# A decoder trunk on eight cores: attention probabilities transposed by DMA in four of eight passes

**Profiler page.** One profiled execution on the slowest core, in us unless ns is written; L12 is line 12 of the kernel. 1 busy time (PEld: TensorE's weight loads), 2 busy tenths in 40 slices (PEclk: granted clock), 3 DMA queues, 4 the chain that ended last, 5 costly groups with the idle time before them and its releaser, 6 DMA issues.

```text
span 2676.7 us, 57121 instructions; the slowest of 8 cores (2670.9 to 2676.7 us)
## 1 busy us (share of the span) xinstructions
PE 2540.0 (95%) x18693; PEld 1493.7 (56%) x19028; DVE 1749.2 (65%) x4904; ACT 1061.3 (40%) x2339; POOL 383.7 (14%) x718
## 2 busy tenths in 40 slices
PE   6999999999999999999999999999999989999994
PEld 3656556555565555555555444465555555555552
DVE  2556541878657786577865877766765777677645
ACT  1444320544325443154431544244441543354434
POOL 2111011111111111111111111111111212111110
PEclk9999999999999999999999999999999999999997
DMA  9656477777677666766667876876666989966673
GB/s 171 121 106 115 76 126 126 127 127 122 108 124 111 108 101 104 127 112 108 103 108 125 133 118 114 154 124 106 106 108 114 165 146 154 161 107 107 100 142 119
DMA packets 116158, 323.49 MB, mean 121 GB/s; under 512 B 12576, under 2 KB 42016, under 8 KB 115744
## 3 DMA queue, kind: packets, MB, share of 16 engines
q0 software_dynamic: 105888, 299.35, 68.9%
q1 hardware_dynamic: 9984, 20.47, 2.3%
HBM read 610.69 MB, written 8.39 MB: 231 GB/s over the span
## 4 chain that ended last, share of the span: by engine, by line
PE 80%; DVE 10%; issue 5%; DMA 3%; ACT 2%; DVEq 0%; POOL 0%; ACTq 0%; POOLq 0%
PE psum L498 50%; PE psum L531 19%; DMA arena<-wA 2%; PE psum L600 2%; PE psum L585 2%; PE psum L574 2%; PE psum L544 2%; DVE arena L840 1%; DVE arena L871 1%; PE psum L508 1%; PE psum L559 1%; DVE arena L974 1%; DVE arena L968 1%; DVE arena L883 1%; DVE arena L891 0%
## 5 line engine op out<-in xcount | busy, mean ns | idle before, releaser
L498 PE MATMUL psum<-arena 128*128 128x128 bf16 (+4 forms) x10873 | 1678.7, 309 | 60.8 <-DVE arena L996 15.2
L498 PEld LDWEIGHTS psum<-arena 128*128 128x128 bf16 x11120 | 908.8, 98 | 741.5 <-issue 74.6
L531 PE MATMUL psum<-arena 128*128 128x512 bf16 (+3 forms) x3515 | 528.7, 309 | 6.7 <-DMA arena<-wO 2.0
L871 DVE CUSTOM_DVE_ANT_0 arena<-psum,arena 128x256 f32<-128x256 f32 x608 | 269.9, 481 | 273.5 <-PE psum L574 272.2
L531 PEld LDWEIGHTS psum<-arena 128*128 128x128 bf16 x3584 | 295.3, 98 | 235.2 <-issue 8.3
L760 ACT ACTIVATE arena<-arena 128x257 f32<-128x257 f32 x608 | 302.9, 501 | 166.2 <-DVE arena L871 165.5
L1089 POOL DMA_DIRECT2D arena<-wA x272 | 144.9, 533 | 1160.7 <-PE psum L498 982.9
L1074 DVE SCALAR_TENSOR_TENSOR arena<-psum,arena 128x640 f32<-128x640 f32 (+3 forms) x128 | 101.2, 791 | 210.0 <-PE psum L531 209.2
L883 DVE TENSOR_SCALAR arena<-arena 128x256 bf16<-128x256 f32 x608 | 188.3, 351 | 69.2 <-DVE arena L878 54.0
L713 ACT ACTIVATE arena<-arena 128x640 f32<-128x640 f32 (+3 forms) x128 | 112.6, 890 | 287.7 <-DVE arena L986 287.7
L695 ACT ACTIVATE arena<-psum 128x640 f32<-128x640 f32 (+3 forms) x128 | 86.4, 675 | 306.7 <-PE psum L498 301.3
(11 more groups left out here) (85 smaller groups left out, 1996.2 us busy)
## 6 DMA issues: line engine op xcount, KB each, us to landing
arena<-wA POOLq DMA_DIRECT2D x272, 512.0 KB, 6.4
arena<-wG POOLq DMA_DIRECT2D x128, 512.0 KB, 6.3
arena<-wO POOLq DMA_DIRECT2D x128, 512.0 KB, 6.3
arena<-wE POOLq DMA_DIRECT2D x128, 64.0 KB, 6.1
arena<-xT SPq DMA_DIRECT2D x4, 1536.0 KB, 14.1
arena<-xT SPq DMA_DIRECT2D x4, 1280.0 KB, 8.6
outT<-arena SPq DMA_DIRECT2D x16, 320.0 KB, 2.4
arena<-wP POOLq DMA_DIRECT2D x32, 128.0 KB, 6.5
```

Of the source, the lines that this page charges most:

```text
L498: mm = pe.matmul(out[:, c:d], lhsT=W[:, dc, :], rhs=xh(p, dc, a + c, a + d), start=(dc == 0), stop=(dc == DC - 1))
L531: mm = pe.matmul(out[:, a:b], lhsT=W[:, c, :], rhs=ab(p, c)[:, a:b], start=(k == 0), stop=(k == DC - 1))
L871: dve.tensor_tensor_reduce(out=SC[:, k, hd, 0:256], in0=score_bank[:, hd * 256:hd * 256 + 256], in1=pair[:, hd, :], scale=-0.125, scalar=S ...
```

**Old kernel.**

| what | value |
|---|---|
| time, median of 3 runs | 2679.65 us |
| the profiled execution | 2678.28 us |
| its span on the slowest core | 2676.7 us |
| TensorE (PE) busy | 2540.0 us, 95% |
| VectorE (DVE) busy | 1749.2 us, 65% |
| ScalarE (ACT) busy | 1061.3 us, 40% |
| GpSimd (POOL) busy | 383.7 us, 14% |
| chain that ended last | PE 80%, DVE 10%, issue 5%, DMA 3%, ACT 2% |
| DMA queue of the weights (q0) | 299.35 MB, 68.9% of 16 engines' span |
| DMA queue of SyncE (q1) | 20.47 MB, 2.3% |

**Task.**

```python
def hybrid_layer(x, p_i, w_in, b_in, w_out, ...):          # four layers, one after the other
    h = jnp.einsum('bsd,dc->bsc', x, w_in) + b_in          # D_MODEL 2048
    q, k, v, g_attn, u_pool, g_pool = jnp.split(h, SPLIT_POINTS, axis=-1)
    a = banded_sink_attention(q, k, v, sinks, bias_hqk, valid) * jax.nn.silu(g_attn)
    b = multiscale_pool(u_pool, w_pool, pool_scale) * jax.nn.silu(g_pool)
    mix = jnp.einsum('bsc,cd->bsd', jnp.concatenate([a, b], axis=-1), w_out)
    ple = jax.nn.sigmoid(jnp.einsum('bsd,de->bse', x, w_gate_ple)) * jnp.einsum('bsp,pd->bsd', p_i, w_ple)
    return layer_norm(DEEPNORM_ALPHA * x + mix + ple, ln_gain, ln_bias)

def banded_sink_attention(q, k, v, sinks, bias_hqk, valid):  # 16 heads of 64, blocks of 128 queries
    ...
    scores = jnp.einsum('bnqhgd,bnkhd->bnhgqk', qb, kb) * scale + bias_hqk   # 256 keys a block
    m = jnp.maximum(jnp.max(scores, axis=-1, keepdims=True), s_sink)
    e = jnp.exp(scores - m)
    probs = e / (jnp.sum(e, axis=-1, keepdims=True) + jnp.exp(s_sink - m))
    out = jnp.einsum('bnhgqk,bnkhd->bnqhgd', probs, vb)
```

**Change tried.** In the passes with five blocks from layer 1 on (`cross`: 1A, 1B, 2B and 3B), the four transposes on TensorE and the copy on ScalarE are replaced by one DMA transpose, issued by SyncE, from the probabilities (128 x 512, bf16) to the place that PV reads. Probabilities and turned probabilities have three places there instead of two, and PV comes four slots behind the scores instead of three. The PSUM bank of the turns is then free: in all passes other than the two of layer 0, the PLE products and most pool maps leave the ring and share a spare place with the sums for the layer norm. Those sums come in slots 19, 24 and 30 instead of 25, 29 and 33, in all passes.

```diff
+        self.cross = self.nb == 5 and l > 0
+        self.ringed = not self.cross and self.nb > 4
+        self.deep = 3 if self.cross else 2
...
-            self.slots[25 + 4 * k].part.append(k)
+            at = (19, 24, 30)[k]
+            self.slots[at].part.append(k)
...
-            (self.slots[at + 3].value if at + 3 <= last else self.late).append(n)
+            to = at + (4 if self.cross else 3)
+            (self.slots[to].value if to <= last else self.late).append(n)
...
-    spare_bank = psum_t[:, 4:6, :].rearrange("p a b -> p (a b)")
+    spare_banks = [psum_t[:, 5 - k:7 - k, :].rearrange("p a b -> p (a b)") for k in range(2)]
...
-            if s.kind == "g":
+            if s.kind == "g" and p.ringed:
                 through.append((p, "e", s.idx))
-            through += [(p, "map", jb) for jb in s.map if jb < 7]
+            through += [(p, "map", jb) for jb in s.map if jb == 6 or p.ringed and jb < 7]
...
+    def prob_tile(p, n):
+        k = n % p.deep
+        return PR[:, k] if k < 2 else A.view(rab + 21504, [2, 256], BF16)
...
+    def values_through(p, n):
+        if n >= p.deep:
+            return value_mm[p, n - p.deep]
+        return value_mm[last_sub(prev(p))] if prev(p) is not None else None
...
+        def free_spare(p, user):
+            users = spare_users(p)
+            n = users.index(user)
+            kind, k = users[n - 1]
...
+            elif kind == "e":
+                pe.wait_ge(*ple_sum[p, k])
+            elif kind == "map":
+                pe.wait_ge(*b_out[p, k])
+            else:
+                pe.wait_ge(*root_step[prev(p), k, 1])
...
-                for n in s.turn:
-                    turns(p, n)
+                if not p.cross:
+                    for n in s.turn:
+                        turns(p, n)
...
+        def turn(p, n):
+            sp.wait_ge(*prob_out[p, n, 1])
+            if values_through(p, n) is not None:
+                sp.wait_ge(*values_through(p, n))
+            sp.dma_start_transpose(out=turned_tile(p, n).rearrange("p a (b c) -> p (a b) c", b=2),
+                                   in_=prob_tile(p, n).rearrange("p a b -> p (a b)")).then_inc(*turn_in[n % 3].up())
...
+            if p.cross:
+                for n in range(len(p.subs)):
+                    turn(p, n)
```

More of the change, by code:

```diff
@@ L149, in __init__ @@
         for k in range(3):
-            self.slots[25 + 4 * k].part.append(k)
+            at = (19, 24, 30)[k]
+            self.slots[at].part.append(k)
             for i in range(4):
-                self.slots[25 + 4 * k + i].root += [(k, 4 * i + m) for m in range(4) if 4 * i + m < NROOT]
+                self.slots[at + i].root += [(k, 4 * i + m) for m in range(4) if 4 * i + m < NROOT]
         self.late = []
@@ L361, in bank @@
     def bank(key):
-        return ring(through_no[key] % 2) if key in through_no else spare_bank
+        return ring(through_no[key] % 2) if key in through_no else spare_banks[1 if key[0].ringed else 0]
     def sig(name, keys):
@@ L373, in build_program @@
     sub_no = {k: i for i, k in enumerate(of_subs)}
+    crossed = [(p, n) for p, n in of_subs if p.cross]
+    straight = [(p, n) for p, n in of_subs if not p.cross]
     two_heads = [(p, n, hd) for p, n in of_subs for hd in range(2)]
@@ L391, in build_program @@
     score_mm = sig("score_mm", of_subs)
-    turn_mm = sig("turn_mm", of_subs)
+    turn_mm = sig("turn_mm", straight)
     value_mm = sig("value_mm", of_subs)
@@ L403, in build_program @@
     prob_exp = sig("prob_exp", two_heads)
-    turn_out = sig("turn_out", of_subs)
+    turn_out = sig("turn_out", straight)
     row_sq = sig("row_sq", [(p, d) for p, d in rows if p is not final])
@@ L441, in build_program @@
     vb_in = [Landing(nc, stack, "in_vb%d" % l) for l in range(L)]
+    turn_in = [Landing(nc, stack, "in_turn%d" % k) for k in range(3)]
     out_done = Landing(nc, stack, "out")
@@ L446, in last_sub, with turned, turned_tile, spare_users @@
         return p, len(p.subs) - 1
+    def turned(key):
+        if not key[0].cross:
+            return turn_out[key]
+        k = key[1] % 3
+        return turn_in[k].nth(1 + [x for x in crossed if x[1] % 3 == k].index(key))
+    def prob_tile(p, n):
+        k = n % p.deep
+        return PR[:, k] if k < 2 else A.view(rab + 21504, [2, 256], BF16)
+    def turned_tile(p, n):
+        k = n % p.deep
+        return PTT[:, k] if k < 2 else A.view(rab + 20480, [2, 256], BF16)
+    def values_through(p, n):
+        if n >= p.deep:
+            return value_mm[p, n - p.deep]
+        return value_mm[last_sub(prev(p))] if prev(p) is not None else None
+    def spare_users(p):
+        order = []
+        for s in p.slots:
+            order += [("e", s.idx)] if s.kind == "g" and not p.ringed else []
+            order += [("map", jb) for jb in s.map if jb == 7 or jb < 6 and not p.ringed]
+            order += [("sum", k) for k in s.part if prev(p) is not None and k < len(stat_parts(prev(p)))]
+        return order
     def sub_before(p, n, k=1):
@@ L532, in out_chunk @@
             mm.then_inc(*chunk_mm.up(key))
+        def free_spare(p, user):
+            users = spare_users(p)
+            n = users.index(user)
+            kind, k = users[n - 1]
+            if n == 0:
+                if no[p]:
+                    pe.wait_ge(*b_out[prev(p), 7])
+                    if not prev(p).cross:
+                        pe.wait_ge(*turn_out[last_sub(prev(p))])
+            elif kind == "e":
[4 more added lines that the diff above has]
+                pe.wait_ge(*root_step[prev(p), k, 1])
         def ple(p, d):
@@ L539, in ple @@
             pe.wait_ge(*we_in[n % 2].nth(n // 2 + 1))
-            free_bank(key)
+            if p.ringed:
+                free_bank(key)
+            else:
+                free_spare(p, ("e", d))
             W = WE[:, n % 2, :].rearrange("p (a b) -> p a b", a=2)
@@ L555, in pool_map @@
             else:
-                pe.wait_ge(*score_in[last_sub(p) + (1,)])
+                free_spare(p, ("map", jb))
+                if p.ringed:
+                    pe.wait_ge(*score_in[last_sub(p) + (1,)])
             for kc in range(2):
@@ L577, in turns @@
         def turns(p, n):
-            P = PR[:, sub_no[p, n] % 2]
+            P = prob_tile(p, n)
             pe.wait_ge(*prob_out[p, n, 1])
-            if sub_before(p, n) is not None:
-                pe.wait_ge(*turn_out[sub_before(p, n)])
+            if n:
+                pe.wait_ge(*turn_out[p, n - 1])
+            elif prev(p) is not None:
+                pe.wait_ge(*b_out[prev(p), 7])
             for hd in range(2):
@@ L589, in values @@
             j, i = p.subs[n]
-            PT = PTT[:, sub_no[p, n] % 2]
+            PT = turned_tile(p, n)
             if n == 0:
@@ L594, in values @@
                     pe.wait_ge(*carry[prev(p), "v"])
-            pe.wait_ge(*turn_out[p, n])
+            pe.wait_ge(*turned((p, n)))
             if sub_before(p, n) is not None:
@@ L606, in stats @@
             if d == 0:
-                pe.wait_ge(*turn_out[last_sub(final)])
+                pe.wait_ge(*b_out[final, 7])
             for k in range(2):
@@ L626, in sum_up @@
                 pe.wait_ge(*row_sum[q, DC - 1, 1])
-                pe.wait_ge(*b_out[q, 7])
-            else:
-                pe.wait_ge(*root_step[q, k - 1, 1])
+            free_spare(passes[no[q] + 1], ("sum", k))
             for i in range(2):
@@ L750, in act_program @@
                     gate(p, s.kind, s.idx)
-                for n in s.turn:
+                for n in s.turn if not p.cross else []:
                     act.wait_ge(*turn_mm[p, n])
-                    if sub_before(p, n, 2) is not None:
-                        act.wait_ge(*value_mm[sub_before(p, n, 2)])
-                    act.activation(out=PTT[:, sub_no[p, n] % 2], in_=turn_bank, func=AF.Copy).then_inc(*turn_out.up((p, n)))
+                    if values_through(p, n) is not None:
+                        act.wait_ge(*values_through(p, n))
+                    act.activation(out=turned_tile(p, n), in_=turn_bank, func=AF.Copy).then_inc(*turn_out.up((p, n)))
                 for n in s.score:
@@ L879, in score_norm @@
             dve.wait_ge(*prob_rec[p, n])
-            if sub_before(p, n, 2) is not None:
-                dve.wait_ge(*turn_mm[sub_before(p, n, 2)])
+            if n >= p.deep:
+                dve.wait_ge(*(turned((p, n - p.deep)) if p.cross else turn_mm[p, n - p.deep]))
+            elif prev(p) is not None:
+                dve.wait_ge(*value_mm[last_sub(prev(p))])
             for hd in range(2):
-                dve.tensor_scalar(out=PR[:, k, hd, :], in0=SC[:, k, hd, 0:256], scalar1=REC[:, k, hd:hd + 1], scalar2=None,
+                dve.tensor_scalar(out=prob_tile(p, n)[:, hd, :], in0=SC[:, k, hd, 0:256], scalar1=REC[:, k, hd:hd + 1], scalar2=None,
                                   op0=ALU.mult).then_inc(*prob_out.up((p, n, hd)))
@@ L1147, in sp_program @@
```

(17 more changed lines are left out.)

**Predicted.** TensorE was taken to set the time in the four passes, busy 354 of 360 us in two stretches. 2680 - 35 (turns) - 5 (ring) is 2640; 5 us given back makes 2645 us, range 2622 to 2715.

**Outcome.** Change in run time: -1.3%.

The kernel takes 2646.31 us (median of 4 runs, 2637.62 the lowest) against 2679.15 us before (4 runs): a ratio of 0.9868, 95% interval 0.9838 to 0.9899, so 33 us or 1.3% faster.

A forecast was written before the change was run, and what follows sets the result against it.

The forecast's parts named there:

- 160 x 0.22 = 35 us: In the four passes of five blocks, four transposes per pair leave TensorE's queue, 0.22 us for each of 160 pairs: 35 us.
- the 219 ns of one matmul in its group: The group's mean for one transpose on TensorE, taken as pipeline latency and not used as the price.
- ScalarE's copies: The evictions leaving ScalarE in the four passes, 588 ns each, were said to give nothing by themselves.
- The term for the PSUM ring: PLE product and pool maps leave the ring of two banks; TensorE short of 6 us per 360 us; 5 us allowed.
- The latency: Between probabilities and PV, the transpose has about two slots of 5 us more, so its latency should be hidden.
- late values and spare-bank waits: A few late values and waits for the spare bank may give 5 us back.
- The DMA engines: 160 moves of 128 KB, about 1 us per 5 us slot, beside weights at share 0.68 to 0.70: fits, barely.
- The strongest way to slower: Transposes take twice that or more, engines asked for 1.08, four passes stretch 8%, about 2790 us; slower by over 2%: 0.2.

**Why the prediction was right, and which terms were mis-sized.**

In what follows a turn is the four transposes of one pair of heads, PV the product that reads them, a chunk 16 matmul steps for 128 output columns, and the ring the two places in PSUM that chunks, PLE products and pool maps use in turn. 1A, 1B, 2B and 3B are the passes of five blocks with 40 pairs each.

- **Main cause: 160 turns left TensorE's queue, at 0.22 us a turn.** TensorE is 98% busy or more in these passes. Putting the four transposes back on TensorE as idle work, with all else as in the change, brought pass 1B from 321.4 to 330.0 us and 2B from 319.6 to 328.5: 8.6 and 8.9 us for 40 turns, 0.22 us each, some 33 to 35 us over four passes, and the kernel to 2674.94 and 2678.00 us. The prediction took 160 x 0.22 = 35 us from the chain of waits and not the 219 ns of one matmul in its group (0.9 us a turn), and that step was right.
- **ScalarE's copies** of the turned probabilities, 588 ns each, were said to give nothing by themselves. With the extra turns on TensorE but no copies back on ScalarE nearly all of the 33 us is lost again, which bears this out.
- **The term for the PSUM ring was mis-sized, and its role not seen.** The prediction allowed 5 us for taking PLE products and pool maps out of the ring, because TensorE was hardly ever idle. With turns on TensorE the freed ring is worth little: about 2.6 us in a pass of five blocks (332.6 to 330.0 us), and with the earlier layer-norm sums about 4 us in 2A. But with the turns gone and the ring kept, 1B came only to 328.7 us and the whole kernel to 2674.59: behind each PLE product the next chunk needs the bank that ScalarE's tanh is still reading, and the turn had stood in that gap. The slot of such a product took 5.61 us with the turn, 5.61 us without it, and 5.33 us with the ring freed too. So 7.3 of the 11.2 us that 1B gained came only when the ring was freed as well. Without it the sum of 35 us would have failed.
- **The latency** was expected to be hidden by two slots. Nearly: transposes land 6.9 us after issue in the median, and the few late ones cost. With no transposes at all the kernel took 2632.24 us against 2646.31, so the moves cost 14 us, where the prediction had 5 us for late values and spare-bank waits together. The loss sits in pass 1A (four cores, a stall of 6.4 to 7.3 us and a lower granted clock behind it) or in 3B. In 1A the late transpose met a peak of the weights' loading, with a DMA share of 1.06 and 1.01 at that place already before; why those cores and not the others, and why 3B, is open. With PV only three slots behind the scores the kernel took 2667.66 us (the middle of three runs): the fourth slot is worth about 21 us.
- **The DMA engines** were expected to be asked for 1 us in 5 more and to hold. A transpose of 128 KB took 1.02 us of all 16 engines, 1.4 us in 1B with what the weights' packets lengthened, and the share in 1B went from 0.68 to 0.88. The strongest way to slower that the prediction named, weights landing late in every slot, needed twice the 1 us. Passes 1B and 2B without any transposes (322.1 and 319.6 us) were no shorter than with them (321.4 and 319.6), so no such cost was there. That the estimate met the measured figure is partly luck: it scaled the landing time of a store, 2.4 us for 320 KB, and SyncE's plain transfers hold the engines for only 0.39 us per 128 KB.
- **The sum.** Ring and turns gave 11 to 12 us in each of 1B, 2B and 3B, 10 to 11.5 in 1A on cores without a stall (1.8 of it from the earlier layer-norm sums), 2A and 3A some 5 us, and pass 0B lost 0.8: 48 to 50 us; the kernel without any transposes, which has no late ones, was 48 us below before. Late transposes take 14 of these back in the median. Forecast 2645 us, measured 2646.31: the two terms that were too small, 5 us for the ring (13 to 15, as what the turns leave of the 48) and 5 us for the late transposes (14), nearly cancel. The mechanism was right, but so close a hit is luck.

**What to carry to other kernels.**

On an engine that is full, price a removed instruction by its piece in the chain of waits, and then ask what it covered: behind it there may be a wait that only its own time hid, and the removal pays only with that wait taken away too. When work moves to the DMA engines, compare the share they have left with the move's share, and leave slack for the slowest landings instead of the median one; a few late ones of 160 cost 14 us here, and the others nothing that could be seen. Look at the share where the traffic peaks too, not only at the mean of a pass.

**What the runs showed of the hardware that was not expected.**

A transpose of 128 x 512 bf16 within SBUF took 1.02 us of all 16 engines, 2.6 times what the plain transfers of the same queue took per byte, and 544 packets, each under 512 B. On one core it landed 2.7 to 19.7 us after issue, with 6.9 in the median; the latest was in flight for 20 us, the last 10 of them at a DMA share of 1.29 and 1.35. The stall that followed cost more than itself: TensorE waited 7.3 us, the granted clock, 1.00 in the stretch of 5 us in which it stopped, was 0.71 and 0.61 in the next two, and the pass was 8 to 9 us longer (334.5 us, against 325.2 on a core without a stall and 326.6 in the kernel without transposes).
